# Output projection in two passes, the modulation select in sixteen small matmuls, one modulation weight block used earlier: a two-layer transformer step with 64 experts

## What was changed

Four things are altered together. The select reads `rada` with a stride of eight columns and is made of sixteen matmuls (64 stationary columns by 4 moving ones) instead of four (128 by 8); the 0/1 matrix, the view that VectorE reads and the host's order of `w_ada` follow. Block 10 of the modulation is used ahead of the keys' up-projection (`UK`), and so is loaded ahead of the `mla` weights instead of behind them. The output projection first runs k = 2 to 7 for all eight column blocks, then waits for the retention and turns it, then runs k = 0, 1 for all eight; before, three blocks ran ahead of the turn, the fourth between the turn and the wait for its copy, and the last four ran all eight k in one go.

```diff
-            a[32 * j + g, 12, 5 + G * j + g] = 1.0
+            a[32 * j + g, 12, 5 + (j // 2) * 4 + g * 2 + j % 2] = 1.0
...
-ADA_AT = [{"P2": [4, 5], "P3": [6, 7], "P4": [8], "UQ": [9], "M": [10, 11], "P0a": [12], "P0b": [13],
+ADA_AT = [{"P2": [4, 5], "P3": [6, 7], "P4": [8], "UQ": [9], "UK": [10], "M": [11], "P0a": [12], "P0b": [13],
...
-                tt(mod[:, la, 2 * q:2 * q + 2], PS[:, 6, 0:32].rearrange("p (s c g) -> p s c g", s=2, g=G),
+                tt(mod[:, la, 2 * q:2 * q + 2], PS[:, 6, 0:32].rearrange("p (c s g) -> p s c g", s=2, g=G),
...
-                for c in range(4):
-                    ins = mmul(PS[:, 6, 0:32].rearrange("p (j c g) -> p c j g", j=4, c=4)[:, c], rada[:, c * P:c * P + P],
-                               col("sel", 8), start=True, stop=True)
+                for c in range(NC_):
+                    for half in range(2):
+                        ins = mmul(PS[64 * half:64 * half + 64, 6, 4 * c:4 * c + 4],
+                                   rada[:, :].rearrange("p (t c) -> p c t", c=NC_)[:, c], col("sel", 8)[:, half:8:2],
+                                   start=True, stop=True)
...
-                for c in range(3):
-                    project_out(c, (4, 5, 6, 7, 2, 3), True, False)
+                for c in range(NC_):
+                    project_out(c, (2, 3, 4, 5, 6, 7), True, False)
                 pe.wait_ge(S["ret_mixed"], l + 1)
                 pe.wait_ge(S["kv_ready"], l + 1)
                 turn_mix(0, 4)
-                project_out(3, (4, 5, 6, 7, 2, 3), True, False)
                 pe.wait_ge(S["mixT_d"], 2 * l + 2)
                 for c in range(NC_):
-                    if c < 4:
-                        ins = project_out(c, (0, 1), False, True)
-                    else:
-                        ins = project_out(c, (4, 5, 6, 7, 2, 3, 0, 1), True, True)
+                    ins = project_out(c, (0, 1), False, True)
...
-    for n in ("w_out", "sh_w_down", "w_ada"):
+    for n in ("w_out", "sh_w_down"):
```

More of the change, by code:

```diff
@@ L2046, in laid_out @@
     named = {n: a for n, a in i.items() if n not in PACKED}
-    for n in ("w_out", "sh_w_down", "w_ada"):
+    for n in ("w_out", "sh_w_down"):
         a = i[n]
-        named[n] = a.reshape(*a.shape[:-1], -1, P, NC_).swapaxes(-1, -2).reshape(a.shape)
+        named[n] = a.reshape(*a.shape[:-1], P, NC_).swapaxes(-1, -2).reshape(a.shape)
     named["packed_x"], named["packed_first"] = x, np.concatenate(first, axis=1)
```

## The program it belongs to

```python
def trunk_layer(x, cond, lw, lam_init, ropes, ctx):
    mod = (jax.nn.silu(cond) @ lw['w_ada'] + lw['b_ada'])[:, None, :]
    shift1, scale1, gate1, shift2, scale2, gate2 = jnp.split(mod, 6, axis=-1)
    h = rmsnorm(x, lw['norm_mix']) * (1 + scale1) + shift1
    mix, new_ctx = token_mixers(h, lw, lam_init, ropes, ctx)
    x = x + gate1 * (mix @ lw['w_out'])
    h = rmsnorm(x, lw['norm_ffn']) * (1 + scale2) + shift2
    x = x + gate2 * moe_ffn(h, lw)
    return x, new_ctx
```

## Where the time went without the edit

| | |
|---|---|
| time, median of 3 runs | 1386.74 us (1386.65 to 1387.04) |
| the profiled execution's own time | 1387.04 us |
| its span | 1385.2 us |
| TensorE matmul busy | 1256.7 us (91%) |
| VectorE, ScalarE busy | 276.8 us (20%), 233.9 us (17%) |
| DMA, mean rate over the span | 358 GB/s, 496.16 MB |
| the chain that ended last | PE 67%, DMA 28%, DVE 2% |

### Its profile

One profiled execution on the slowest core, in us unless ns is written; L12 is line 12 of the kernel. 1 busy time (PEld: TensorE's weight loads), 2 busy tenths in 40 slices (PEclk: granted clock), 3 DMA queues, 4 the chain that ended last, 5 costly groups with the idle time before them and its releaser, 6 DMA issues.

```text
span 1385.2 us, 22873 instructions
## 1 busy us (share of the span) xinstructions
PE 1256.7 (91%) x9680; PEld 860.7 (62%) x9680; DVE 276.8 (20%) x696; ACT 233.9 (17%) x516; POOL 2.7 (0%) x13
## 2 busy tenths in 40 slices
PE   4999999999998898888999999999999789888976
PEld 2566687667666565646565668766767465555644
DVE  2142244111110110101033424511011010101012
ACT  2143213110100000000133421311000001000101
POOL 0000000000000000000000000000000000000000
PEclk9999999999999999999999999999999999999998
DMA  9886639899999999999956554899999999999990
GB/s 391 343 337 252 267 128 407 354 421 421 420 421 421 421 423 422 422 422 421 396 190 254 206 200 160 366 367 418 421 421 420 421 422 422 422 421 423 421 409 35
DMA packets 81025, 496.16 MB, mean 358 GB/s; under 512 B 10560, under 2 KB 12864, under 8 KB 24640
## 3 DMA queue, kind: packets, MB, share of 16 engines
q1 hardware_dynamic: 76752, 492.68, 86.9%
q10 hardware_dynamic: 4208, 2.52, 0.6%
HBM read 493.17 MB, written 2.00 MB: 357 GB/s over the span
## 4 chain that ended last, share of the span: by engine, by line
PE 67%; DMA 28%; DVE 2%; SPq 1%; ACT 1%; issue 1%; DVEq 0%; ACTq 0%
DMA dn<-in_exp_w_down 18%; PE PS L1909 14%; PE PS L1938 12%; PE PS L1503 8%; PE PS L1841 7%; PE PS L1848 7%; DMA gu<-in_exp_w_gate 5%; PE PS L1762 4%; DMA gu<-in_w_in 2%; PE PS L1440 2%; PE PS L1807 2%; PE PS L1471 2%; DMA gu<-in_w_ada 2%; PE PS L1577 1%; PE PS L1885 1%
## 5 line engine op out<-in xcount | busy, mean ns | idle before, releaser
L1909 PE MATMUL PS<-gu,arena 128*32 128x256 f32 (+1 forms) x3072 | 319.6, 383 | 1.8 <-issue 1.8
L1909 PEld LDWEIGHTS PS<-gu,arena 128*32 128x32 f32 (+1 forms) x3072 | 187.4, 118 | 79.8 <-issue 19.8
L1938 PE MATMUL PS<-arena 128*64 128x512 f32 (+1 forms) x336 | 174.3, 667 | 60.8 <-DMA dn<-in_exp_w_down 59.3
L1938 PE MATMUL PS<-dn,arena 128*32 128x512 f32 (+1 forms) x688 | 182.1, 631 | 0.0
L1841 PE MATMUL PS<-arena 128*128 128x128 f32 x1408 | 176.3, 278 | 0.5 <-ACT arena L923 0.5
L1841 PEld LDWEIGHTS PS<-arena 128*128 128x128 f32 x1408 | 164.1, 192 | 17.9 <-issue 16.7
L1848 PE MATMUL PS<-arena 128*128 128x256 f32 x704 | 159.6, 380 | 1.4 <-ACT arena L905 1.4
L1909 PE MATMUL PS<-arena 128*64 128x256 f32 (+1 forms) x672 | 151.9, 379 | 0.0
L1848 PEld LDWEIGHTS PS<-arena 128*128 128x128 f32 x704 | 130.4, 190 | 19.8 <-ACT arena L905 3.2
L1358 DVE TENSOR_TENSOR arena<-arena,PS 128x256 f32<-128x256 f32 x44 | 18.5, 421 | 564.1 <-ACT arena L919 564.1
L905 ACT ACTIVATE arena<-PS 128x512 f32<-128x512 f32 x88 | 52.6, 597 | 458.5 <-PE PS L1938 458.5
(11 more groups left out here) (232 smaller groups left out, 989.1 us busy)
## 6 DMA issues: line engine op xcount, KB each, us to landing
gu<-in_exp_w_gate SPq DMA_DIRECT2D x106, 1024.0 KB, 16.3
gu<-in_exp_w_up SPq DMA_DIRECT2D x86, 1024.0 KB, 17.6
dn<-in_exp_w_down SPq DMA_DIRECT2D x86, 1024.0 KB, 18.3
gu<-in_w_ada SPq DMA_DIRECT2D x24, 2048.0 KB, 10.8
arena<-in_exp_w_up SPq DMA_DIRECT2D x42, 1024.0 KB, 14.8
arena<-in_exp_w_down SPq DMA_DIRECT2D x42, 1024.0 KB, 16.8
xh<-in_exp_w_gate SPq DMA_DIRECT2D x22, 1024.0 KB, 11.3
gu<-in_w_in SPq DMA_DIRECT2D x8, 2048.0 KB, 12.6
```

Of the source, the lines that this page charges most:

```text
L1909: ins = mmul(PS[w * h:w * h + w, 5, FF * half:FF * half + FF], xg[:, k, w * h:w * h + w], weights[half][:, k], start=(k == 0), stop=(k == ...
L1938: ins = mmul(PS[w * h:w * h + w, 7 - n, :], hidT[:, j * P + w * h:j * P + w * h + w], weights[:, j, 512 * n:512 * n + 512], start=(j == 0) ...
```

## On the chip

New time over old: 1.0093, so slower.

| | before | changed |
|---|---|---|
| time, median | 1386.70 us (1385.95 to 1387.04, 4 runs) | 1398.55 us (1397.62 to 1399.88, 4 runs) |
| ratio, 95% interval | | 1.0093 [1.0075, 1.0111] |
| the profiled execution's own time, span | 1387.04, 1385.2 us | 1402.05, 1400.2 us |
| granted clock, mean | 0.965 | 0.958 |
| PE busy, matmuls | 1256.7 us, 9680 | 1272.1 us, 9824 |

The change makes the kernel slower by 0.93%, which is 12.9 us (10.4 to 15.4). The changed kernel's 29 executions on record run from 1396.54 to 1404.80 us, with a mean of 1399.6 us.

The account below looks back on a forecast made before the run. TensorE was taken to bound both mixers, DMA the experts behind them. Projection 5.6 us plus selects 4.5 less 0.5 for the moved block gave some 9.5 us; with 2 us off for the experts, 1394 us, between 1388 and 1399.

Parts of the forecast that it names:

- the term for a lower granted clock: TensorE behind a wait or select: the prediction gave no such term, so nothing was added for it.
- the moved weight block: Mixer: earlier block 10 removes a 1.28 us wait, later mla weights may cost about as much; 0.5 us of gain booked.
- The projection's own waits: Output projection: about 0.9 us for the copy, squares 3.8 us against 1.90 us; 2.8 us a layer, 5.6 us in both.
- The select: Six selects in the mixers: 32 records for 8, 1.1 us more each; five on TensorE's path, perhaps 4.5 us.
- What the DMA-paced experts swallow: Experts behind the mixers: 2 us taken off, as half of w_out is released about 5 us earlier and expert loads start sooner.
- Earlier release of weights as a way to faster: Expert stream moves forward 2 to 3 us in each layer and swallows the losses: 1382 us; chance of faster 0.07.

## Review

### Why the prediction had the right sign and too small a size

Forecast was a rise of 7.3 us to 1394 us, between 1388 and 1399 us; measured was 12.9 us (0.93%, interval 0.75 to 1.11%), with a median of 1398.55 us and a mean over 29 executions of 1399.6 us, at the upper edge of that range or just above it. The step that failed is the price of what stands behind a wait or a select: the prediction took every instruction at its duration in the kernel before, so the term for a lower granted clock was nothing, and it measured 5.4 of the 15.0 us in the profiled execution. A second term, the moved weight block, was booked as a gain of 0.5 us, and cost up to 4.9 us.

The main cause of the loss is that TensorE, which bounds both mixers, loses time in two places. The output projection in two passes costs 8.0 us when nothing else is changed (ratio 1.0058 [1.0040, 1.0076]), and undoing it alone takes the loss from 12.9 to 6.2 us. The select with a stride of eight columns costs 7.6 us alone (1.0055 [1.0041, 1.0068]). The two do not simply add up: with the moved weight block undone, and both of them left in, the loss is 10.3 us (7.1 to 13.6). In the profiled execution of the changed kernel the sum closes: 6.0 us of the projection's waits, 5.2 us of five longer selects, 5.4 us of lower clock, 0.5 us around the moved block and 2.0 us of a late start that is mostly not the change's, less 4.2 us that came back at the edges of the expert stages.

- **The projection's own waits: right.** The prediction had 0.9 us of waiting for the copy of the turned retention and 3.8 us for the squares, 2.8 us a layer more than before. The changed kernel waits 0.79 us and 3.81 us, and the norm's matmul comes 2.96 and 3.00 us later in the two layers. When all eight column blocks end in the last 7 us, VectorE has 2.0 us of work for each pair that TensorE ends every 1.7 us, and can't have finished the early ones before.
- **The clock behind a wait or a select: the term that was put at nothing.** In the changed kernel's trace, the stretch of the norm's matmuls behind the longer wait was granted 0.58 of the clock instead of 0.71, and cost 1.06 us more in each layer. Behind the last select of a layer the granted clock fell from 1.00 to 0.76, which cost 1.65 us a layer on transposes and small matmuls that the change does not touch. Together that is the 5.4 us. The Trainium skill, in "TensorE: Matmul & The Clock Gate", section "What's actually happening", says that the engine's default is the half clock and that activity releases it. The traces agree for the waits, behind which less than the full clock is granted (0.71 behind 1.90 us, 0.58 behind 3.81 us); behind the strided select the clock was low too, though TensorE shows as busy all through it. Neither loss comes every time. Behind the last strided select of a layer the 14 transposes took over 2.4 us in six of eight cases (four kernels, two layers) and 1.69 us in two, and 1.69 us in all eight cases with the old select or with sixteen matmuls that read neighbouring columns; so the strided select brings the fall. Behind the wait for the squares it is weaker: of ten cases with the wait of 3.8 us, from the norm's matmul to the transposes behind the router four took 0.9 to 1.1 us longer and six took the 9.2 us of the kernel before. With the two-pass projection alone neither layer lost anything there, so its 8.0 us do not show that loss. Each of these figures is from one execution of a kernel. The mean granted clock was 0.961 in the 29 executions of the changed kernel and 0.967 in 17 of the kernel before, which fits, but shows no cause.
- **The select: right figure by luck, wrong reason.** The prediction took 1.1 us more for each select because 32 records replace 8; 2.09 us against 1.06 us was measured. (It booked 4.5 us in all, though five times 1.1 us is 5.5; measured were 5.2 us.) But with sixteen matmuls that read neighbouring columns the select takes 1.10 us, and the weight load 138 ns instead of 217 ns: the number costs nothing, the stride of 32 bytes costs all. The Trainium skill, in "SBUF — State Buffer", section "Door 1: The DMA port swizzle", says that accesses run at full rate only while neighbouring ones share a line of 16 bytes, so that a stride of up to four float32 is free; the trace agrees for a weight load with a stride of eight (217 ns against 138 ns).
- **The moved weight block: too low.** The prediction let the earlier block of modulation weights take away a wait of 1.28 us and cost about as much, and booked 0.5 us of gain that it did not work out. The wait did go. But the attention's weights, which now load behind the block, came 2.50 us late in the changed kernel and 3.80 to 4.91 us late in three kernels that differed elsewhere, and behind those three waits 8 matmuls took 3.38 to 3.73 us instead of 1.97 us. Three pairs of kernels differ in the moved block alone: added to the two-pass projection it takes the loss from 8.0 to 12.9 us, added to the strided select from 7.6 to 6.2 us, and added to both from 10.3 to 12.9 us. In the first pair the intervals only touch, in the other two they overlap; with the block put back, three of four executions lay below the fastest of the changed kernel's 29. So a cost is likely, and its size is not the same in each kernel.
- **What the DMA-paced experts swallow: too small.** The prediction took 2 us off. The DMA stream carried the lag of the mixers through the saturated stretches unchanged (10.4 to 10.5 us over 140 MB in layer 0, 17.6 to 17.7 us over 120 MB in layer 1). At the edges of the expert stages the profiled execution got 1.3 and 2.9 us back. The second comes with a last pair of experts that runs in 7.13 us instead of 8.81 us. That pair is fast in all five kernels with sixteen select matmuls and slow in all three with four. In each of the five, the instruction queue moves 53 packets and not 52. That the place of the program's fetches decides it is only a guess. And in the times the gift doesn't show: the strided select alone cost 7.6 us, where its trace has 2.1 us.
- **Earlier release of weights as a way to faster: it did not come.** Half of the output weights is released before the retention is turned, as the prediction said, and the DMA stream of the changed kernel was under 2 us late at 60 MB moved; at 80 MB it was 11 us late again. The two-pass projection alone was slower by 8.0 us.

Undoing the select alone gave nothing in the times (1.0093 [1.0076, 1.0110]), though the first experts of layer 1 start 6.1 us earlier in its trace than in that of the changed kernel. That kernel is the two-pass projection plus the moved block, the pair in which the block costs most (8.0 to 12.9 us), and its trace shows the longer wait for the attention's weights (3.80 us) and the slow last pair. With sixteen matmuls that read neighbouring columns, where the select is as short and the last pair is fast, the single execution took 1393.4 us, although that wait was 4.91 us. Why the block costs more beside one select than beside the other stays open.

### To carry to other kernels

Hold back some independent matmuls for the gap between a turn and the copy that it waits for, and let output blocks finish spread out, so that the engine behind them can keep pace. Lay data out on the host so that a stationary operand is read in neighbouring columns: their stride, not their number, set the price here. When a change makes a wait on TensorE longer or its weight loads slower, price the instructions behind it at both clocks and give a range: here the same stretch behind the same wait took 9.2 us in six cases and 10.1 to 10.3 us in four.

### What the hardware showed that was not expected

Sixteen weight loads of 64 neighbouring columns with 4 moving columns each cost as much as four of 128 with 8 (1.10 and 1.06 us); with a stride of eight float32 they cost 2.09 us. TensorE can drop to the half clock behind 2.09 us of such strided loads although it is shown busy without a gap from their start: the stretch behind them was granted 0.76. It did so in six of eight cases, and in none of eight behind the other two forms of the select. And behind the three waits of 3.80 to 4.91 us for the attention's weights, eight matmuls took 3.38 to 3.73 us instead of 1.97 us.
